# Every product of a core's own 80 tokens as four 32-column tiles of TensorE side by side, in whole words, with the results as quarter rows on 128 partitions

## The diff under test

Qs, qx, gate, branch, wo, up and down all take whole words, without parts. The 80 tokens are padded to 96, three groups of 32. For one k-step and one group, four products of 32 stationary columns (the same tokens) and 128 moving columns each (four different quarters of the 512) write to the four quarters of the partitions, so that a result lies as 128 partitions by three groups of 128 words. The elementwise work, the residual and the layer norm follow in that layout; the norm's statistics are put together across quarters by one product with a constant matrix, and the turns are three full 128x128 transposes. The five buffers of the high parts join the ring of slots from gate load 7 on. Input rows and norm rows are loaded, and the result stored, by quarters in small transfers.

```diff
+QUAD = 32
+QUADS = P // QUAD
+GROUPS = -(-OWN // QUAD)
+OWNP = GROUPS * QUAD
+SPREAD = GROUPS * P
...
-WHOLE = ("ks", "vs", "qs", "qx", "branch")
+NARROW = ("qs", "qx", "gate", "branch", "wo", "up", "down")
+WHOLE = ("ks", "vs") + NARROW
 SPLIT = [n for n, (name, i) in enumerate(LOAD_ORDER) if n and name not in WHOLE]
 SPLIT_AT = {n: m for m, n in enumerate(SPLIT)}
 
...
@@ -130,7 +135,7 @@
         if n == FIRST_X:
             queue = list(range(SLOTS, SLOTS + X_SLOTS)) + queue
         if n == FIRST_MID:
-            queue = mid + queue
+            queue = mid + high + queue
...
         OB, UV = (tiles(new(n, NT * H * P, R_B)) for n in ("off32_T", "u_rows"))
         GB, U = (tiles(new(n, NT * H * P, R_U)) for n in ("g_spread", "inverse_T"))
 
-        xw = by(new("x_own_kept", KT * OWN, R_PAD + 3584), KT)
-        xop = [by(a, KT) for a in parts("x_own", KT * OWN, low=R_PAD + 3584)]
-        assert 3584 + KT * OWN <= 8 * PADW
...
@@ -469,22 +486,61 @@
             def token_job(name, stage, i, lhsT, ksteps=KT, load0=0, pool="m"):
 
                 b = claim(stage, i, pool=pool)
-                whole_words = name in WHOLE
-                rows = (lhsT(0) if whole_words else lhsT(0)[0]).shape[-1]
+                rows = lhsT(0)[0].shape[-1]
                 for n in range(ksteps // 2):
                     w = weights(name, load0 + n)
                     for j in range(2):
                         k, c = 2 * n + j, slice(512 * j, 512 * j + 512)
-                        if whole_words:
-                            mm = pe.matmul(ps[b][0:rows, :], lhsT(k), w[:, c], start=k == 0, stop=k == ksteps - 1)
-                        else:
-                            mm = product(ps[b][0:rows, :], lhsT(k), [a[:, c] for a in w], k == 0, k == ksteps - 1)
+                        mm = product(ps[b][0:rows, :], lhsT(k), [a[:, c] for a in w], k == 0, k == ksteps - 1)
                     if n == ksteps // 2 - 1:
                         used(mm, stage, i)
                     else:
                         used(mm)
                     yield
 
+            def own_product(b, g, stands, w, k, ksteps, col=0):
+
+                for q in range(QUADS):
+                    c = 512 * (k % 2) + P * q
+                    mm = pe.matmul(ps[b][QUAD * q:QUAD * q + QUAD, col:col + P], stands(k, g), w[:, c:c + P],
+                                   start=k == 0, stop=k == ksteps - 1)
+                return mm
+
+            def freed_by(mm, stage, i, last):
+                if last:
+                    used(mm, stage, i)
+                else:
+                    used(mm)
+
+            def own_job(name, stage, i, stands, ksteps=KT, load0=0, pool="m", banks=None):
+
+                b = claim(stage, i, banks=banks, pool=pool)
+                w, loads = [], ksteps // 2
+                for step in range(GROUPS * loads):
+                    g, n = step // loads, step % loads
+                    if g == 0:
+                        w.append(weights(name, load0 + n, n))
+                    for k in (2 * n, 2 * n + 1):
+                        mm = own_product(b, g, stands, w[n], k, ksteps, P * g)
+                    if g == GROUPS - 1:
+                        freed_by(mm, stage, i, n == loads - 1)
+                    if step % GROUPS == GROUPS - 1:
+                        yield
+
+            def wide_job(name, stage, i, stands, ksteps, load0, banks):
+
+                b = claim(stage, i, banks=banks)
+                for n in range(ksteps // 2):
+                    w = weights(name, load0 + n)
+                    for k in (2 * n, 2 * n + 1):
+                        for g in range(GROUPS):
+                            mm = own_product(b + g, g, stands, w, k, ksteps)
+                    freed_by(mm, stage, i, n == ksteps // 2 - 1)
+                    yield
+
+            def turned_group(src):
+                return lambda k, g: src[:, SPREAD * (k // 4) + P * g + QUAD * (k % 4):SPREAD * (k // 4) + P * g + QUAD * (k % 4) + QUAD]
+
             def keep_clocked(count, bank, src, cols):
 
                 for _ in range(count):
@@ -497,11 +553,8 @@
                 for _ in job:
                     pass
 
-            def own(k):
-                return both(xop, k)
-
-            def own_whole(k):
-                return xw[:, k, :]
+            def own(k, g):
+                return xw[:, k, QUAD * g:QUAD * g + QUAD]
 
             def turned(stage, src, rows):
 
...
+            def turned_spread(stage, src, i=0, banks=None):
+
+                b = claim(stage, i, banks=banks, pool="m")
+                for g in range(GROUPS):
+                    mm = pe.transpose(ps[b][:, P * g:P * g + P], src[:, P * g:P * g + P], ident)
+                last_of(stage, mm, i)
 
             def own_of_window(k, first=OWN0):
...
@@ -850,14 +910,10 @@
             for _ in side:
                 pass
 
-            def turn_rows(stage, j, src, ready):
-
-                pe.wait_ge(sem(ready), j + 1)
-                b = claim(stage, j)
-                for k in range(4):
-                    c = slice((4 * j + k) * P, (4 * j + k + 1) * P)
-                    mm = pe.transpose(ps[b][:, k * OWN:(k + 1) * OWN], src[0:OWN, c], ident[0:OWN, 0:OWN])
-                last_of(stage, mm, j)
+            def merged_turned(j):
+
+                pe.wait_ge(sem("merged_out"), j + 1)
+                turned_spread("mtr", merged[:, SPREAD * j:SPREAD * j + SPREAD], j, banks=(3 + j,))
 
 
             for n, o_T in enumerate((oST, oXT, oGT)):
@@ -870,51 +926,58 @@
                 for name in (("ow", "ows"), ("om", "oms"), ("ogt",))[n]:
                     pe.wait_ge(*said_by(f"{name}_out"))
                 for half in range(2):
-                    job = token_job("branch", "branch", 2 * n + half, lambda k: o_T[:, k, :], ksteps=4,
-                                    load0=4 * n + 2 * half, pool="g")
+                    job = own_job("branch", "branch", 2 * n + half, lambda k, g: o_T[:, k, QUAD * g:QUAD * g + QUAD], ksteps=4,
+                                  load0=4 * n + 2 * half, banks=((2 * n + half) % 3,))
                     if n == 2 and half == 1:
                         next(job)
-                        turn_rows("mtr", 0, merged, "merged_out")
+                        merged_turned(0)
                     whole(job)
 
             def out_job(half):
-                return token_job("wo", "wo", half, lambda k: both(mT, k), load0=4 * half, pool="g")
-
-            def after_turns(stage, job, second=None):
-
-                pe.wait_ge(sem(f"{stage}_out"), 1)
-                next(job)
-                next(job)
-                if second is not None:
-                    turn_rows(stage, 1, *second)
-                pe.wait_ge(sem(f"{stage}_out"), 2)
-                whole(job)
-
-            after_turns("mtr", out_job(0), (merged, "merged_out"))
+                return wide_job("wo", "wo", half, turned_group(mT), KT, 4 * half, ((5, 6, 7), (0, 1, 2))[half])
+
+            job = out_job(0)
+            pe.wait_ge(sem("mtr_out"), 1)
+            next(job)
+            next(job)
+            merged_turned(1)
+            pe.wait_ge(sem("mtr_out"), 2)
+            whole(job)
             whole(out_job(1))
-            bank = 5 + turn["m"] % 3
-            pe.wait_ge(*said_by(*held[bank]))
-            keep_clocked(4, bank, cst, 512)
+
+            def row_stats(j):
+
+                pe.wait_ge(sem("stats_out"), j + 1)
+                b = claim("lns", j, banks=(3,))
+                last_of("lns", pe.matmul(ps[b][:, 0:12 * GROUPS * QUADS], const("same_row"), spread_stats, start=True, stop=True), j)
+
+            pe.wait_ge(*said_by(*held[4]))
+            keep_clocked(2, 4, cst, 512)
+            row_stats(0)
+            keep_clocked(2, 4, cst, 512)
+            x1_rows = by_group(x1)
+            for g in range(GROUPS):
+                pe.wait_ge(sem("x1_out"), g + 1)
+                b = claim("xtr", g, banks=(5 + g,))
+                for half in range(2):
+                    mm = pe.transpose(ps[b][:, P * half:P * half + P], x1_rows[:, half, g, :], ident)
+                last_of("xtr", mm, g)
+            pe.wait_ge(sem("xtr_out"), GROUPS)
 
             def hidden_turned(j):
                 pe.wait_ge(sem("hid_out"), j + 1)
-                b = claim("htr", j)
-                for k in range(4):
-                    mm = pe.transpose(ps[b][:, k * OWN:(k + 1) * OWN], hid[j % 2][0:OWN, k * P:(k + 1) * P],
-                                      ident[0:OWN, 0:OWN])
-                last_of("htr", mm, j)
+                turned_spread("htr", hid[j % 2], j, banks=(3 + j % 2,))
+
+            def turned_x1(k, g):
+                at = 2 * P * g + P * (k // 4) + QUAD * (k % 4)
+                return x1T[:, at:at + QUAD]
 
             for j in range(8):
-                job = token_job("up", "up", j, lambda k: both(x1T, k), load0=4 * j)
+                whole(own_job("up", "up", j, turned_x1, load0=4 * j, banks=(j % 3,)))
                 if j:
```

(159 more changed lines are left out.)

101 lines of the change are left out of this document (44 added, 57 removed).

## What the kernel has to compute

```python
# D_MODEL 1024, SEQ 512, DEC_BATCH 8, DEC_SEQ 16, CHUNK 64, N_MEM 256, D_FF 4096, all float32
def split_in(h):        # h = x @ w_in -> gdn q|k|v 1536, a 4, b 4, z 512, q_s 512, k_s 128, v_s 128, q_x 512, gates 3*1024
...
def merge_and_channel_mix(x, branches, gate_pre, w_branch, w_o, ln1_g, ln1_b, w_up, w_down, ln2_g, ln2_b):
    gates = jnp.split(jax.nn.sigmoid(gate_pre.astype(jnp.float32)).astype(x.dtype), N_BRANCH, axis=-1)
    merged = gates[0] * (branches[0] @ w_branch[0])
    for i in range(1, N_BRANCH):
        merged = merged + gates[i] * (branches[i] @ w_branch[i])
    x = layer_norm(DN_ALPHA * x + merged @ w_o, ln1_g, ln1_b)
    hidden = jnp.square(jax.nn.relu(x @ w_up))
    return layer_norm(DN_ALPHA * x + hidden @ w_down, ln2_g, ln2_b)
...
# for the prompt and for the 8 streams:
qkv, a, b, z, q_s, k_s, v_s, q_x, gate_pre = split_in(x @ w_in[l])
o_g, conv_new, s_new = gdn_branch(...)        # causal conv, chunked gated delta rule, gated RMSNorm
o_s = swa_prompt / swa_sample(...)            # sliding-window attention with sinks
o_x = mem_attention(q_x, mk, mv)              # cross-attention into 256 memory tokens
x = merge_and_channel_mix(x, (o_g, o_s, o_x), gate_pre, ...)
```

## Where the time went without the edit

| | before |
|---|---|
| time, median of 3 | 400.85 us |
| profiled execution, its time / span of its slowest core | 400.78 us / 399.0 us |
| TensorE (PE) busy | 370.7 us, 93%, 2141 products |
| weight loads of TensorE (PEld) busy | 265.9 us, 67% |
| VectorE (DVE) / ScalarE (ACT) / GpSimd (POOL) busy | 279.5 / 208.3 / 66.1 us |
| DMA moved | 84.69 MB, mean 212 GB/s |
| chain that ended last | PE 60%, DMA 15%, DVE 15%, ACT 4% |

### Its profile

The page is one execution under the profiler, slowest core; times in us unless marked ns, Lnnn a source line. Parts: engine busy times, 40 slices in busy tenths (PEclk is TensorE's granted clock), DMA queues, the critical chain, the costliest instruction groups (busy, mean ns, idle before and its releaser), DMA issues.

```text
span 399.0 us, 5632 instructions; the slowest of 8 cores (395.2 to 399.0 us)
## 1 busy us (share of the span) xinstructions
PE 370.7 (93%) x2141; PEld 265.9 (67%) x2141; DVE 279.5 (70%) x399; ACT 208.3 (52%) x326; POOL 66.1 (17%) x70
## 2 busy tenths in 40 slices
PE   6899799899998999999999999998989999899892
PEld 4697698685666978999866666434646666555551
DVE  0766775525698981549379985357989997877975
ACT  2636440249367414375274641243658885856660
POOL 2600000030097005021046670000000000000000
PEclk9999899999999999999999999999999999999997
DMA  7998520007962719700967884799859999999961
GB/s 208 323 221 272 185 76 32 2 4 203 306 229 35 205 28 253 252 2 18 276 222 250 276 249 170 206 299 335 298 206 285 326 327 339 343 303 324 337 235 33
DMA packets 28389, 84.69 MB, mean 212 GB/s; under 512 B 7526, under 2 KB 7638, under 8 KB 28234
## 3 DMA queue, kind: packets, MB, share of 16 engines
q1 hardware_dynamic: 26986, 80.44, 64.1%
q0 software_dynamic: 1376, 3.89, 3.9%
HBM read 82.88 MB, written 1.55 MB: 212 GB/s over the span
## 4 chain that ended last, share of the span: by engine, by line
PE 60%; DMA 15%; DVE 15%; ACT 4%; issue 3%; SPq 2%; DVEq 0%
PE psum L466 35%; DMA ring<-w_all 15%; PE psum L479 9%; PE psum L590 7%; DVE ring_low L1344 4%; PE psum L840 2%; PE psum L824 2%; PE psum L596 1%; SPq L974 1%; DVE sub_terms L1486 1%; DVE sub_t L1487 1%; DVE conv_acc L1372 1%; ACT ring_high L1103 1%; ACT k_rest L1214 1%; DVE den_w L1533 1%
## 5 line engine op out<-in xcount | busy, mean ns | idle before, releaser
L1103 ACT CAST ring_high<-ring 128x1024 fp32r<-128x1024 f32 x119 | 123.1, 1049 | 57.2 <-DMA ring<-w_all 33.9
L1344 DVE TENSOR_TENSOR ring_low<-ring,ring_high 128x1024 fp32r<-128x1024 f32 x103 | 129.2, 1286 | 18.5 <-ACT ring_high L1103 17.1
L1014 POOL TENSOR_TENSOR ring_low<-ring,ring_high 128x1024 fp32r<-128x1024 f32 x16 | 39.8, 2493 | 51.1 <-ACT ring_high L1103 51.1
L466 PE MATMUL psum<-x_parts_high,ring_high 128*128 128x264 f32 x112 | 32.4, 289 | 2.0 <-DVE ring_low L1344 1.6
L466 PE MATMUL psum<-x_parts_low,ring_high 128*128 128x264 f32 x112 | 32.0, 286 | 0.0
L466 PE MATMUL psum<-x_parts_high,ring_low 128*128 128x264 f32 x112 | 32.0, 285 | 0.0
L466 PE MATMUL psum<-ring_high,hidden_T_high 128*80 128x512 f32 x64 | 25.7, 402 | 3.7 <-DVE ring_low L1344 3.6
L466 PE MATMUL psum<-ring_high,x_T_high 128*80 128x512 f32 x64 | 25.5, 399 | 0.5 <-DVE x_T_low L1357 0.5
L466 PE MATMUL psum<-ring_high,hidden_T_low 128*80 128x512 f32 x64 | 25.2, 395 | 0.0
L466 PE MATMUL psum<-ring_high,x_T_low 128*80 128x512 f32 x64 | 25.2, 394 | 0.0
L466 PE MATMUL psum<-ring_low,hidden_T_high 128*80 128x512 f32 x64 | 25.2, 393 | 0.0
(11 more groups left out here) (385 smaller groups left out, 749.8 us busy)
## 6 DMA issues: line engine op xcount, KB each, us to landing
ring<-w_all SPq DMA_DIRECT2D x142, 512.0 KB, 9.2
ln_rows<-ln SPq DMA_DIRECT2D x4, 512.0 KB, 8.3
x_window<-xT SPq DMA_DIRECT2D x3, 528.0 KB, 9.1
mem_T<-memT POOLq DMA_DIRECT2D x1, 1024.0 KB, 11.6
cst<-consts POOLq DMA_DIRECT2D x1, 704.0 KB, 8.5
x_window<-xT SPq DMA_DIRECT2D x2, 264.0 KB, 6.8
cache_mem_k_T<-cmkT POOLq DMA_DIRECT2D x1, 512.0 KB, 9.5
cache_mem_v<-cmv POOLq DMA_DIRECT2D x1, 512.0 KB, 12.9
```

Source lines behind the costliest of these rows:

```text
L466: mm = pe.matmul(out, stands[x], moves[w], start=start and n == 0, stop=stop and n == 2)
L1014: pool.tensor_tensor(ring_low[slot], ring[slot], ring_high[high % HIGHS], ALU.subtract).then_inc(sem("w_low_pool"), 1)
L1103: act.copy(ring_high[m % HIGHS], ring[PLAN[n][0]]).then_inc(sem("w_high"), 1)
L1344: dve.tensor_tensor(ring_low[slot], ring[slot], ring_high[m % HIGHS], ALU.subtract).then_inc(sem("w_low"), 1)
```

## Timing with the edit

The kernel now needs 14.7% more time.

The changed kernel takes 459.42 us (median of 4 runs, 456.71 to 463.04) against 400.92 us for the kernel before: ratio 1.1469, 95% interval 1.141 to 1.1529. It is 58.5 us slower, where 379 us was forecast. (The weights are 142 loads, as the profile counts them, not 143.)

The account below looks back on a forecast made before the run. TensorE's steps were taken to set the pace, loads close behind and binding up and down; 28 us won on TensorE's path, part taken back by loads, net about 22 us from 401, gave 379 us, range 363 to 398.

Parts of the forecast that it names:

- The tiles run at once, and a step takes 0.64 us: All 232 steps: four tiles side by side, a group 0.215 us, a step 0.64 instead of 0.69 split or 0.86 whole.
- 28 us of TensorE's path are won: TensorE's path: 9 us from 192 split steps, 9 us from 40 whole ones, 10 us of waits behind casts and subtractions.
- a doubled spacing that would cost 148 us: TensorE's issue at twice 13 ns: a step costs 1.28 us, 232 steps lose 148 us, kernel about 520 us.
- the chance of 0.21 for a slower kernel: Chance given to a slower kernel; strongest way there was TensorE's issue of 24 weight loads and 24 products a step.
- The norms' ends and the last stores come out even: Norms' ends and last stores: claimed to come out about even, with no gain or loss counted.
- Transfers are pulled forward into the recurrence by five more slots: Up and down: their win comes only from transfers pulled forward into the recurrence by five more slots; no separate size.
- Up and down become bound by the loads: Up and down: two steps take 1.28 us, less than a load's 1.54, so the DMA binds and takes part back.
- the 10 us put down for waits behind the casts: Casts and subtractions of loads and the turned rows' parts leave ScalarE and VectorE; an estimated 10 us of waits go.

## Afterwards

### Why the prediction was wrong

The main cause of the measured 459 us is that TensorE ran out of instructions. They come in blocks of 256 (a packet of 16,384 bytes each). The change makes 48 instructions of a step (128 words of depth by 512 output columns) that had six or four, so a block lasts 3.4 us, and the next one has to come through the DMA engines that carry the weights. TensorE stood still at the ends of 22 to 27 blocks, 46.5 us a core (median; 42.5 to 52.5). With the same instructions and an eighth of the weight bytes 4 to 7 such pauses were left and the kernel took 412.4 us; with four wide products a step instead of twelve narrow ones, all of the bytes and more streaming, there was none and it took 437.2 us.

- *The tiles run at once, and a step takes 0.64 us.* Right: the median step took 0.655 us, its 24 product records one every 27 ns on average. The Trainium skill (TensorEngine Tiling (Array Packing), Key Properties) says that different tiles can load weights and multiply in parallel; the trace agrees.
- *28 us of TensorE's path are won.* This is the step that failed, by a term that was left out. The pace was taken from eight records in a row, and the forecast named the issue rate as the danger, as a doubled spacing that would cost 148 us. The spacing held; the supply broke off between blocks. So the chance of 0.21 for a slower kernel didn't rest on what made it slower. The missing term is 46.5 us, and it could have been looked for: 232 steps of 48 instructions, instead of 192 of six and 40 of four, are some 9,800 more, 38 more blocks, in stretches where the DMA was up to 0.93 busy.
- *Nothing was said of the clock.* The granted clock fell to 1.2 GHz more often, on the slowest core six times of nine within 2 us after a pause: a core spent 29.0 us at that level before its last product (median), against 5.1 us before the change. At half pace that is about 12 us more (half the difference, an estimate, as TensorE wasn't always busy). With four wide products it was 3.4 us.
- *The norms' ends and the last stores come out even.* Wrong: twelve stores of 0.6 us each to issue made the stretch behind the last product 14.4 us instead of 7.3; with the rows laid out by the host, and so three stores, it was 9.0.
- *Transfers are pulled forward into the recurrence by five more slots.* Not in this form: 28 small loads held the queue for 18 us, and the DMA was 0.27 busy from 191 to 216 us. Rows laid out by the host, so that two loads and three stores do, gave some 13 us in all (445.5 us).
- *Up and down become bound by the loads.* Wrong: the DMA was 0.71 and 0.50 busy in them, as TensorE's pauses slowed the consumer. The price was misread too: in the kernel before these stretches use 64 loads in 98 us, but they move 28.9 MB, 55 loads of 0.52 MB, so a load took some 1.8 us and not 1.54; and down waited for loads there already, 31 us of its chain.
- *The gain itself was sized too high.* With the rows laid out by the host and an eighth of the weight bytes, both losses nearly gone, the kernel took 402.4 us, level with the kernel before (ratio 1.0047, 0.9985 to 1.0109). Up took 47.1 us against 46.8: 64 steps of 0.655 and eight turns of 0.48 are 45.8 us, where 64 of 0.69 were 44.2 and the rest turns. Of the 10 us put down for waits behind the casts there were hardly more to win than 4.5: TensorE waited 9.9 us for the low parts in the kernel before, and 5.4 are left, behind products that the change doesn't touch.

The parts add up roughly: 46.5 for pauses, 12 for the clock and 13 for small transfers are 72 us; measured were 58.5, so TensorE's path won about 13, an estimate. Some 5 us may be counted twice, as the pauses were 41.4 us with the rows laid out by the host. What decides when the next block is asked for no run shows, nor was another way to bring instructions tried.

### What to carry to other kernels

Before cutting products into narrow ones, divide 256 instructions by the new rate and compare with the time that a fetch takes beside the kernel's own transfers: here a block streams in 3.4 us, and from one block's start to the next the slowest core took 3.4 to 3.8 us with quiet DMA engines and up to 7.8 us under weight traffic. Width per instruction is part of the price of tiles side by side; whether they pay with wide products no run here shows (a step of four products of 512 columns took 0.86 to 0.88 us, dearer than the 0.69 of split words). And a layout that splits one transfer into twelve has to be paid in issue time, above all behind the last product; let the host lay the rows out.

### What the runs showed of the hardware that I had not expected

- The next block of TensorE's instructions was fetched late: 1.1 to 1.2 us after the current block's start in the last blocks of the changed kernel's slowest core, with quiet DMA engines. Before pauses of over 2 us (94 on the eight cores) it was fetched 3.1 to 5.1 us after the start in nine cases of ten, and TensorE went on 1.3 to 1.5 us after it had landed. The packet itself took 0.9 to 1.3 us there and 0.9 to 1.5 us here; the wait ahead of it made the difference.
- Four 32-column tiles kept a product record going every 27 ns (128 columns) and every 107 ns (512 columns) on average, whole words, so that the pace went with the width.
- The granted clock went with the pauses: before the last product a core spent 29.0 us at 1.2 GHz in the changed kernel (median), 12 us with the rows laid out by the host and an eighth of the weight bytes, 3.4 us with four wide products a step.
